# Adaptive-norm modulation in a decoder trunk on one core: one bank and one turn a block in place of two

## The chip, the cores and the metric

The kernel runs on one core of one Trainium2 chip. The metric is the device time of one execution in microseconds. Engines are named as in the profile: PE (TensorE matmul), PEld (its weight loads), DVE (VectorE), ACT (ScalarE), POOL (GpSimd), SP (SyncE, which issues the weight transfers).

## The reference

Two layers over 256 tokens of width 1024. Each layer has an attention and convolution half and an expert half, and both are modulated by a vector computed from the condition `c`:

```python
c_act = jax.nn.silu(c)
for l in range(DEPTH):
    mod = (c_act @ w_ada[l] + b_ada[l])[:, None, :]          # 6 x 1024
    sh1, sc1, g1, sh2, sc2, g2 = jnp.split(mod, 6, axis=-1)
    h = rms_norm(x) * (1.0 + sc1) + sh1
    proj = h @ w_in[l]
    ...                     # norms, rope, selected attention, convolution
    x = x + g1 * (mixed @ w_out[l])
    h2 = rms_norm(x) * (1.0 + sc2) + sh2
    x = x + g2 * peer_ffn(h2, peer_wq[l], peer_sub_keys[l], peer_u[l], peer_v[l])
```

`peer_ffn` picks 128 expert rows for each token (8 heads by 16) from a table `peer_u`, takes their dots with h2, and sums as many rows of `peer_v` with the gated coefficients. All data are f32. What this change concerns is `mod`: a vector of 1024 times a matrix of 1024 x 6144 for each layer, whose six parts of 1024 are needed in two layouts. The shifts and scales (parts 0, 1, 3, 4) scale rows of the transposed activations, so they are needed with the channel on the partition. The gates g1 and g2 (parts 2 and 5) scale columns of token-major data, so they are needed as rows, the same on all 128 partitions.

## The kernel before

The work is cut into four token blocks p = 0 to 3, layer l = p // 2 and token half t = p % 2. For each, `first(p)` has the norm, the projections, the index scores and the convolution, and `second(p)` the attention, output projection, second norm, expert queries and choice. The expert rows of block p are gathered by POOL, one indirect DMA for each of 128 rows of u and 128 of v (L625, L633), into 13 row slots. DVE takes the dots of the u rows (L1357), PE sums the v rows (L827) in four column groups of 32 output partitions. While block p is gathered, block p + 1 is worked out by the other engines. For p = 0 there is nothing to gather yet.

Weights come in pieces of 1 MB, issued by SP in the order in which PE uses them, into a ring of slots (nine at the start, four later). A slot is given back when PE has used its piece.

`plan()` writes out by hand one order of blocks (weights) and jobs (uses of a PSUM bank). The jobs go round four banks (`RING`): `open_job` waits until the bank's last user has given it back. `full[b]` and `free[b]` count.

Modulation is one block ("ada", l, j) for each part j of layer l: 12 blocks of 1024 columns, four pieces each. `ADA` says where each runs: (0, 0) and (0, 1) before everything ("pre"), (0, 2) at "S" of p = 0 behind the first attention products, (0, 3) at "mix" behind the attention, (0, 4) at "out" behind the output projection, (0, 5) in p = 1, layer 1 from the tail of p = 1 to "S" of p = 3. In each of them:

- PE opens two banks, one for each half of 512 columns. In each bank the 512 columns stand as four groups of 32 partitions by 128 columns. The bias goes in first (L694), with a one-row product of ones for the scales (L697). Then for each of the eight slices of 128 rows of w and each group there is one product: the weights are one column of the activated condition, broadcast to 32 columns, and 128 columns of w stream past (L706). That is 64 products in a block.
- ACT copies 128 x 128 of each bank to `stages` (L1084, helper `evac`), four buffers.
- PE turns each: for shifts and scales one transpose (L664, helper `turn4`), of which ACT takes every 32nd column to `modcol` (L1117). For gates it makes four products with one row of the identity broadcast (L677), of which ACT copies 128 x 512 to `g1` or `g2` (L1113).

Inside one place a block's turn comes after the next block's products (`ada_steps`), so the turns of (0, 0) run behind the products of (0, 1).

What waits for it: `hT` (ACT L1095) takes the turned normed rows (L664, from `hb`) with scale and shift of `modcol`. ACT's exponentials of the attention (L1243) are queued behind the copies of (0, 2). The turns of `hb` for the output projection are queued behind (0, 3) on PE, and those of the second norm behind (0, 4).

Of the kernel before, what the change touches and what calls it, by code (L numbers as in the profile page):

```python
# [12 lines left out]
ALU = mybir.AluOpType  # L13
# [3 lines left out]
P = 128  # L17
# [41 lines left out]
HEAD_SETS = [(0, (0, 2, 4, 6), 128), (0, (1, 3, 5, 7), 128),  # L59
             (1, (0, 2), 256), (1, (4, 6), 256), (1, (1, 3), 256), (1, (5, 7), 256)]  # L60
CHUNKS = [(0, 1), (2, 3, 4, 5)]
ROW_BLOCKS = (4, 5, 10, 11)
FIRST_DOTS = (0, 14, 30, 46)
TAP_STEPS = (24, 18)
V_GROUPS = [((4, 6), 7, (8, 9, 10), 11), ((4, 5, 6, 7), 9, (10, 11, 12), 13)]
# [14 lines left out]
def ada_steps(p, where):  # L80


    steps, turn = [], None
    for l, j in ADA.get((p, where), []):
        steps.append(("ada", l, j))
        if turn:
            steps += [("adaT", turn[0], 2 * turn[1] + i) for i in range(2)]
        turn = (l, j)
    if turn:
        steps += [("adaT", turn[0], 2 * turn[1] + i) for i in range(2)]  # L90
    return steps


def jobs_of(name):

    kind = name[0]
    if kind == "ada":
        return [("ada", name[1], 2 * name[2] + c) for c in range(2)]
    if kind == "wq":
        return [("qp",) + name[1:]]  # L100
    if kind == "wqs":
        return [("qp", name[1], 2 * name[2] + c) for c in range(2)]
    if kind == "outs":
        return [("out", name[1], c) for c in range(2)]
    if kind in PAIRS:
        return [(n, name[1]) for n in PAIRS[kind]]
    if kind == "sk":
        return [("skT", name[1], n) for n in range(4)]
    return [name]
# [11 lines left out]
def plan():  # L121
# [6 lines left out]
    def job(*name):  # L128
        seq.append(("job", name))

    def ada(p, where):
        for step in ada_steps(p, where):
            if step[0] == "ada":
                both(*step)
            else:
                job(*step)

    def both(*name):
        block(*name)
# [10 lines left out]
    for p in range(PARTS):  # L150
        l, t = divmod(p, 2)
# [72 lines left out]
def trunk(nc, x, c, positions, w_ada, b_ada, w_in, q_norm_g, k_norm_g, idx_k_ln_g, idx_k_ln_b,  # L224
# [3 lines left out]
    L = w_ada.shape[0]  # L228
# [7 lines left out]
    KT = D // P  # L236
# [36 lines left out]
    with ExitStack() as ctx:  # L273
        def sb(name, shape, dt=F32):
            return ctx.enter_context(nc.sbuf_tensor(name, shape, dt))
# [7 lines left out]
        g1 = sb("g1", [P, D])  # L283
        g2 = sb("g2", [P, D])
# [15 lines left out]
        g_raw = sb("g_raw", [8, P])  # L300
        gcol = sb("gcol", [P, 8])
        brow = sb("brow", [L * 12, 512])
        stages = sb("stages", [P, 4, P])
        modcol = sb("modcol", [P, L, 6, KT])
        ident = sb("ident", [P, P])
        iota = sb("iota", [P, 16])
# [2 lines left out]
        ones = sb("ones", [1, P])  # L309
# [7 lines left out]
        cact = sb("cact", [P, KT])  # L317
# [49 lines left out]
        full = [sem(f"bank{b}_full") for b in range(RING)]  # L367
# [72 lines left out]
        def bank(name):  # L440
            n = job_at[name]
            return n % RING, n // RING + 1

        def wait_full(eng, name):
            b, n = bank(name)
            eng.wait_ge(full[b], n)
            return ps[:, b, :]
# [135 lines left out]
        def _(pool):  # L583
# [2 lines left out]
            seq_(pool.memset(ident[:, :], 0.0))  # L586
            seq_(pool.affine_select(out=ident[:, :], in_=ident[:, :], compare_op=ALU.not_equal, fill=1.0,
                                    base=0, pattern=[[-1, P]], channel_multiplier=1))
            seq_(pool.memset(ones[:, :], 1.0), ident_made)
            small_loads(pool, 0)  # L590
            seq_(pool.iota(iota[:, :], [[1, 16]], base=0, channel_multiplier=0,
# [16 lines left out]
            o = acc[:, ct, :]  # L608
# [29 lines left out]
        def _(pe):  # L638
# [14 lines left out]
            def open_job(*name):  # L653
                next_is("job", name)
                b, n = bank(name)
                if n > 1:
                    pe.wait_ge(free[b], n - 1)
                return b, ps[:, b, :]

            def turn4(name, srcs):  # L660
                b, o = open_job(*name)
                for i, s in enumerate(srcs):
                    n = s.shape[0]
                    ins = pe.transpose(o[:, i * n:(i + 1) * n], s, ident[0:n, 0:n])  # L664
                ins.then_inc(full[b], 1)

            def ada(p, where, between=()):

                between = list(between)
                for kind, l, b_ in ada_steps(p, where):  # L670
                    if kind == "adaT":
                        st = stages[:, stage_at[(l, b_)] % 4, :]
                        pe.wait_ge(stage_ready, stage_at[(l, b_)] + 1)
                        if b_ in ROW_BLOCKS:
                            b, o = open_job("adaT", l, b_)
                            for q in range(4):
                                ins = pe.matmul(o[:, q * P:(q + 1) * P], ident[:, 32 * q:32 * q + 1].to_broadcast([P, P]),  # L677
                                                st, start=True, stop=True)
                            ins.then_inc(full[b], 1)
                        else:  # L680
                            turn4(("adaT", l, b_), [st])
                        continue
                    name = ("ada", l, b_)
                    next_is("block", name)
                    banks = [open_job(*n) for n in jobs_of(name)]
                    if (l, b_) == (0, 0):
                        pe.wait_ge(brow_landed, 16)
                    plus_one = b_ in (1, 4)
                    for cc, (b, o) in enumerate(banks):
                        r = 12 * l + 2 * b_ + cc  # L690
                        pick = ident[0:L * 12, r:r + 1]
                        for q in range(4):
                            oq = o[32 * q:32 * q + 32, 0:P]
                            pe.matmul(oq, pick.to_broadcast([L * 12, 32]), brow[:, q * P:(q + 1) * P],  # L694
                                      start=True, stop=False)
                            if plus_one:
                                pe.matmul(oq, ones[0:1, 0:32], ones[0:1, :], start=False, stop=False)  # L697
                    ws = piece(name, 0, 2, opened=True)
                    for h in range(4):
                        if h:  # L700
                            ws = piece(name, h, 2)
                        for cc, (b, o) in enumerate(banks):
                            for j in range(2):
                                k = 2 * h + j
                                for q in range(4):
                                    ins = pe.matmul(o[32 * q:32 * q + 32, 0:P], cact[:, k:k + 1].to_broadcast([P, 32]),  # L706
                                                    ws[:, j, 512 * cc + q * P:512 * cc + (q + 1) * P],
                                                    start=False, stop=k == KT - 1)
                            if h == 3:
                                ins.then_inc(full[b], 1)  # L710
                        if h < 3:
                            ins.then_inc(piece_used, 1)
                        if between:
                            between.pop(0)()

# [339 lines left out]

            stage_at = {}
            for where in STAGE_PLACES:
                for kind, l, b_ in ada_steps(*where):
                    if kind == "adaT":
                        stage_at[(l, b_)] = len(stage_at)  # L1060
            pe.wait_ge(ident_made, 1)
            pe.wait_ge(cact_made, 1)
            first(0)
# [12 lines left out]
        def _(act):  # L1076
# [3 lines left out]
            def evac(name, dst, sem_done, src=None):  # L1080

                o = wait_full(act, name)
                b, n = bank(name)
                act.copy(dst, o if src is None else src(o)).then_inc(free[b], 1)  # L1084
                if sem_done is not None:
                    act.wait_ge(free[b], n)
                    act.sem_inc(sem_done, 1)  # L1087
# [11 lines left out]
                act.sem_inc(sem_done, 1)  # L1099

            def ada(p, where):
                for kind, l, b_ in ada_steps(p, where):
                    if kind == "ada":
                        for name in jobs_of((kind, l, b_)):
                            evac(name, stages[:, n_stage[0] % 4, :], stage_ready, src=lambda o: o[:, 0:P])
                            n_stage[0] += 1
                        continue
                    name = (kind, l, b_)
                    o = wait_full(act, name)
                    b, n = bank(name)  # L1110
                    if b_ in ROW_BLOCKS:
                        g, ready = (g1, g1_ready) if b_ < 6 else (g2, g2_ready)
                        act.copy(g[:, 512 * (b_ % 2):512 * (b_ % 2) + 512], o).then_inc(free[b], 1)  # L1113
                        act.wait_ge(free[b], n)
                        act.sem_inc(ready, 1)
                    else:
                        act.copy(modcol[:, l, b_ // 2, 4 * (b_ % 2):4 * (b_ % 2) + 4], o[:, 0:P:32]).then_inc(free[b], 1)  # L1117
                        act.wait_ge(free[b], n)

            def four(o):  # L1120
# [625 lines left out]
```

## Time and profile before

| | before |
|---|---|
| time, median of 3 runs | 1787.32 us (1786.83 to 1787.33) |
| span of the profiled execution, first to last instruction | 1788.5 us |
| mean granted PE clock | 0.772 |
| PE / PEld busy | 1030.2 us / 610.5 us |
| DVE busy | 1081.7 us |
| ACT / POOL busy | 273.6 us / 1017.0 us |
| moved by DMA | 694.04 MB, mean 388 GB/s |

The profile is one execution of its own, and its span stands 1.2 us above the median of the runs. Busy times are sums over the whole span, in which engines work side by side. A matmul record's end is modelled, so that records overlap: a group of records is read by its first start, its count and its length together. Every f32 matmul leaves two records, a transpose one.

### The profile page before, as it was taken

What the parts mean: (1) busy time and instruction counts of PE and PEld (TensorE: products, weight loads), DVE (VectorE), ACT (ScalarE), POOL (GpSimd) and SP (SyncE); (2) the same over time, 40 slices, a digit from 0 to 9 for tenths busy, and PEclk for the clock granted to TensorE, in tenths of its full rate; (3) what the DMA queues carried; (4) which work ended last, traced back from release to release, by engine and by line L of the source; (5) the groups of instructions that cost most, each with busy time, mean ns of one, the idle gap of its engine ahead of it and who ended that gap; (6) DMA issues with size and microseconds to landing.
All of it is one profiled execution on the core that took longest, in us unless ns stands there. A gap on an engine that the chain in (4) does not pass through costs nothing.

```text
span 1788.5 us, 20715 instructions
## 1 busy us (share of the span) xinstructions
PE 1030.2 (58%) x7409; PEld 610.5 (34%) x7409; DVE 1081.7 (60%) x2957; ACT 273.6 (15%) x753; POOL 1017.0 (57%) x1130
## 2 busy tenths in 40 slices
PE   5989886007896579640579658840589730003554
PEld 4667665002363256530236216640226300000111
DVE  1755999896248086848524836789822969992000
ACT  2231244002100024400110002430111000000000
POOL 2611435676554564536645675467665777776774
PEclk8989988558897689855789769875689865557888
DMA  9957997999999999999999999999999999999998
GB/s 348 335 208 250 400 394 299 410 410 409 406 409 408 403 408 396 388 409 409 409 361 408 409 398 406 409 409 409 409 404 409 407 404 409 410 409 394 409 410 330
DMA packets 199416, 694.04 MB, mean 388 GB/s; under 512 B 23942, under 2 KB 23958, under 8 KB 199314
## 3 DMA queue, kind: packets, MB, share of 16 engines
q0 software_dynamic: 147776, 537.19, 75.9%
q1 hardware_dynamic: 51538, 155.54, 22.7%
q8 instruction: 59, 0.97, 0.2%
q14 instruction: 43, 0.35, 0.1%
HBM read 691.60 MB, written 1.05 MB: 387 GB/s over the span
## 4 chain that ended last, share of the span: by engine, by line
DMA 42%; PE 24%; DVE 14%; POOL 12%; issue 6%; ACT 1%; SPq 0%; DVEq 0%; ACTq 0%; POOLq 0%
DMA rows<-in_peer_v,v_at 21%; DMA rows<-in_peer_u,u_at 17%; PE ps L827 8%; DVE rows L1357 7%; POOL rows L633 7%; PE ps L782 6%; POOL rows L625 6%; DMA wring<-in_w_in 2%; PE ps L754 2%; PE ps L724 2%; DMA spread_c<-in_w_ada 1%; PE ps L770 1%; PE ps L664 1%; PE ps L706 1%; ACT hT L1095 1%
## 5 line engine op out<-in xcount | busy, mean ns | idle before, releaser
L625 POOL DMA_INDIRECT rows<-in_peer_u,u_at x512 | 482.3, 942 | 405.0 <-DVE dots L1357 228.3
L1357 DVE CUSTOM_DVE_ANT_0 rows<-rows,ps 128x1024 f32<-128x1024 f32 x512 | 611.0, 1219 | 100.8 <-DMA rows<-in_peer_u,u_at 86.8
L633 POOL DMA_INDIRECT rows<-in_peer_v,v_at x512 | 488.4, 954 | 300.1 <-PE ps L827 176.2
L827 PE MATMUL ps<-rows,spread_c 128*32 128x512 f32 x2048 | 333.9, 782 | 202.8 <-DMA rows<-in_peer_v,v_at 202.7
L664 PE MATMUL ps<-ident,coef 128*128 128x128 f32 x4 | 1.9, 476 | 401.7 <-DVE coef L1701 401.7
L827 PEld LDWEIGHTS ps<-rows,spread_c 128*32 128x32 f32 x2048 | 71.1, 129 | 407.5 <-issue 405.2
L782 PEld LDWEIGHTS ps<-hT,wring 128*128 128x128 f32 x1248 | 147.3, 198 | 26.3 <-issue 24.3
L782 PE MATMUL ps<-hT,wring 128*128 128x128 f32 x1248 | 152.6, 284 | 1.2 <-ACTq L1099 1.2
L664 PEld LDWEIGHTS ps<-ident,coef 128*128 128x128 f32 x4 | 0.7, 183 | 404.6 <-DVE coef L1701 404.6
L754 PE MATMUL ps<-wring,hT 128*128 128x512 f32 x256 | 122.7, 624 | 11.9 <-DMA wring<-in_w_in 5.9
L1129 ACT ACTIVATE diag_eq<-ident,cwT 128x128 f32<-128x128 f32 x372 | 111.7, 387 | 43.5 <-PE ps L808 42.3
L808 PE MATMUL ps<-diag_eq,hc 128*128 128x128 f32 x744 | 106.3, 310 | 20.1 <-ACT diag_eq L1129 19.7
L808 PEld LDWEIGHTS ps<-diag_eq,hc 128*128 128x128 f32 x744 | 102.1, 223 | 26.9 <-ACT diag_eq L1129 25.0
L1370 DVE TENSOR_TENSOR gy<-ps,g 128x512 f32<-128x512 f32 x8 | 5.5, 688 | 161.9 <-PE ps L827 161.8
L1567 DVE MAX8 v<-mixed_use 128x8 f32<-128x128 f32 x64 | 15.6, 285 | 113.3 <-ACTq L1087 111.4
L754 PEld LDWEIGHTS ps<-wring,hT 128*128 128x128 f32 x256 | 48.3, 199 | 74.7 <-issue 57.0
L1084 ACT COPY mixed_use<-ps 128x512 f32<-128x512 f32 x52 | 30.4, 585 | 262.4 <-PE ps L782 149.0
L706 PE MATMUL ps<-wring,cact 128*32 128x128 f32 x1216 | 51.2, 334 | 27.1 <-DMA wring<-in_w_ada 27.1
L1294 ACT ACTIVATE dots<-dots 128x128 f32<-128x128 f32 x4 | 1.2, 309 | 417.0 <-DVE dots L1357 417.0
L1666 DVE TENSOR_TENSOR gy<-ps,g 128x512 f32<-128x512 f32 x8 | 5.5, 691 | 89.9 <-PE ps L754 77.1
L706 PEld LDWEIGHTS ps<-wring,cact 128*32 128x32 f32 x1216 | 43.1, 137 | 39.7 <-DMA wring<-in_w_ada 30.1
L1095 ACT ACTIVATE hT<-ps,modcol 128x128 f32<-128x128 f32 x60 | 22.5, 456 | 145.9 <-PE ps L664 145.0
(222 smaller groups left out, 1171.2 us busy)
## 6 DMA issues: line engine op xcount, KB each, us to landing
wring<-in_w_in SPq DMA_DIRECT2D x41, 1024.0 KB, 14.2
wring<-in_w_ada SPq DMA_DIRECT2D x38, 1024.0 KB, 10.7
wring<-in_peer_wq SPq DMA_DIRECT2D x31, 1024.0 KB, 9.6
wring<-in_w_out SPq DMA_DIRECT2D x14, 1024.0 KB, 17.8
rows<-in_w_ada SPq DMA_DIRECT2D x9, 1024.0 KB, 10.5
rows<-in_peer_u,u_at POOLq DMA_INDIRECT x512, 14.4
rows<-in_peer_v,v_at POOLq DMA_INDIRECT x512, 9.8
spread_c<-in_w_in SPq DMA_DIRECT2D x3, 1024.0 KB, 11.8
```

The costliest lines, as they stand in the source:

```text
L625: pool.indirect_dma_start(row(n), None, u_rows, bass.IndirectOffsetOnAxis(ap=u_at[:, p % 2, k:k + 1], axis=0)).then_inc(row_landed[n % SLO ...
L633: pool.indirect_dma_start(row(n), None, v_rows, bass.IndirectOffsetOnAxis(ap=v_at[:, p % 2, tok:tok + 1], axis=0)).then_inc(row_landed[n % ...
L706: ins = pe.matmul(o[32 * q:32 * q + 32, 0:P], cact[:, k:k + 1].to_broadcast([P, 32]), ws[:, j, 512 * cc + q * P:512 * cc + (q + 1) * P], s ...
L724: ins = pe.matmul(o, lhs[:, 4 * h + j, :], w[:, j, :], start=h + j == 0, stop=4 * h + j == 7)
L754: ins = pe.matmul(o, lhs[:, k, :], w[:, j, 512 * cc:512 * cc + 512], start=k == 0, stop=k == KT - 1)
L782: ins = pe.matmul(o[:, i * P:(i + 1) * P], w[:, j, at:at + P], rhs[:, k, :], start=False, stop=(k, i) == (KT - 1, 3))
L808: ins = pe.matmul(o[:, cols], hc[:, ct, t * P + i:t * P + i + P], tap_diag(p, n, i - i0), start=False, stop=i == TAPS - 1)
L827: ins = pe.matmul(ps[32 * g:32 * g + 32, YB + q, :], spread_c[:, g, a, :], row(n)[:, q * 512:q * 512 + 512], start=a == 0, stop=a == 31)
L1084: act.copy(dst, o if src is None else src(o)).then_inc(free[b], 1)
L1095: ins = act.activation(hT[:, k, :], o[:, i * P:(i + 1) * P], ACT.Identity, bias=0.0 if shift is None else shift[:, k:k + 1], scale=scale[: ...
L1129: ins = act.activation(tap_diag(p, n, i - i0), ident[:, :], ACT.Copy, scale=cwT[:, ct, i:i + 1])
L1357: dve.tensor_tensor_reduce(out=row(n), in0=row(n), in1=h2_shown, scale=1.0, scalar=0.0, op0=ALU.mult, op1=ALU.add, accum_out=dots[:, k:k + ...
```

## The change

- A block has one job and one bank. Its 1024 columns are two halves of 512 (`cc`), and the four groups of 32 partitions are `g = 2 * cc + i`: group g sums the rows of w with i = 0 or 1 of each piece for half cc, 512 columns at a time. So 16 products of 512 columns in place of 64 of 128, and each half's sum lies in two groups.
- The bias is one product of 512 columns for each half, into groups 0 and 2 alone; likewise the ones.
- ACT copies 128 x 512 once to `stages`, two buffers.
- A new constant `halves` (128 x 2) has a one in column cc at the first row of the two groups of half cc. The turn adds the two sums: for shifts and scales four products whose weights are 128 columns of the stage and whose moving operand is `halves` (two columns each), of which ACT takes eight columns at once. For gates, two products with a column of `halves` broadcast to 128 as weights and 512 columns of the stage streaming, one bank for each.
- `ROW_BLOCKS` now names the parts (2, 5). Every block stays at its place of `ADA`.

```diff
-ROW_BLOCKS = (4, 5, 10, 11)
+ROW_BLOCKS = (2, 5)
...
         if turn:
-            steps += [("adaT", turn[0], 2 * turn[1] + i) for i in range(2)]
+            steps.append(("adaT",) + turn)
...
-    if kind == "ada":
-        return [("ada", name[1], 2 * name[2] + c) for c in range(2)]
+    if kind == "adaT" and name[2] in ROW_BLOCKS:
+        return [name + (c,) for c in range(2)]
...
-        stages = sb("stages", [P, 4, P])
+        stages = sb("stages", [P, 2, 512])
+        halves = sb("halves", [P, 2])
...
+            seq_(pool.tensor_tensor(halves[:, :], ident[:, 0:P:64], ident[:, 32:P:64], ALU.add))
             seq_(pool.memset(ones[:, :], 1.0), ident_made)
...
-                        if b_ in ROW_BLOCKS:
-                            b, o = open_job("adaT", l, b_)
+                        if j in ROW_BLOCKS:
+                            for cc in range(2):
+                                b, o = open_job("adaT", l, j, cc)
+                                pe.matmul(o, halves[:, cc:cc + 1].to_broadcast([P, P]), st,
+                                          start=True, stop=True).then_inc(full[b], 1)
+                        else:
+                            b, o = open_job("adaT", l, j)
                             for q in range(4):
-                                ins = pe.matmul(o[:, q * P:(q + 1) * P], ident[:, 32 * q:32 * q + 1].to_broadcast([P, P]),
-                                                st, start=True, stop=True)
+                                ins = pe.matmul(o[:, 2 * q:2 * q + 2], st[:, q * P:(q + 1) * P], halves[:, :],
+                                                start=True, stop=True)
                             ins.then_inc(full[b], 1)
-                        else:
-                            turn4(("adaT", l, b_), [st])
...
-                    banks = [open_job(*n) for n in jobs_of(name)]
+                    b, o = open_job(*name)
...
-                        pick = ident[0:L * 12, r:r + 1]
-                        for q in range(4):
-                            oq = o[32 * q:32 * q + 32, 0:P]
-                            pe.matmul(oq, pick.to_broadcast([L * 12, 32]), brow[:, q * P:(q + 1) * P],
-                                      start=True, stop=False)
-                            if plus_one:
-                                pe.matmul(oq, ones[0:1, 0:32], ones[0:1, :], start=False, stop=False)
+                        oc = o[64 * cc:64 * cc + 32, :]
+                        pe.matmul(oc, ident[0:L * 12, r:r + 1].to_broadcast([L * 12, 32]), brow[:, :],
+                                  start=True, stop=False)
+                        if j in (1, 4):
+                            pe.matmul(oc, ones[0:1, 0:32], ones[0:1, 0:1].to_broadcast([1, 512]), start=False, stop=False)
...
-                                for q in range(4):
-                                    ins = pe.matmul(o[32 * q:32 * q + 32, 0:P], cact[:, k:k + 1].to_broadcast([P, 32]),
-                                                    ws[:, j, 512 * cc + q * P:512 * cc + (q + 1) * P],
-                                                    start=False, stop=k == KT - 1)
+                                k, g = 2 * h + i, 2 * cc + i
+                                ins = pe.matmul(o[32 * g:32 * g + 32, :], cact[:, k:k + 1].to_broadcast([P, 32]),
+                                                ws[:, i, 512 * cc:512 * cc + 512], start=(h, i) == (0, 1), stop=h == 3)
...
+                        evac(name, stages[:, n_stage[0] % 2, :], stage_ready)
...
+                        act.copy(modcol[:, l, j, :].rearrange("p (c q) -> p c q", c=2),
+                                 o[:, 0:8].rearrange("p (q c) -> p c q", c=2)).then_inc(free[b], 1)
```

## Rows read from the trace of the kernel before

**Rows 1.** The page: chain that ended last, granted clock and transfer rate in 40 slices.
```profile
DMA 42%; PE 24%; DVE 14%; POOL 12%; issue 6%; ACT 1%; SPq 0%; DVEq 0%; ACTq 0%; POOLq 0%
...
PEclk8989988558897689855789769875689865557888
...
GB/s 348 335 208 250 400 394 299 410 410 409 406 409 408 403 408 396 388 409 409 409 361 408 409 398 406 409 409 409 409 404 409 407 404 409 410 409 394 409 410 330
```

**Rows 2.** Busy time by stretch (engine, records), then granted clock, DMA share, GB/s.
```profile
275.00:300.00 25.00, 13.54 (x106) 11.75 (x110) 23.18 (x43) 11.28 (x35) 9.60 (x11) 0.77 0.66 264
325.00:350.00 25.00, 0.00 (x0) 0.00 (x0) 24.05 (x39) 0.00 (x0) 17.55 (x20) 0.50 1.03 409
```

**Rows 3.** The chain in order of time, 0 to 160 us: start, us, what.
```profile
31.53 1.93 PE ps L706 x32
...
38.62 16.18 PE ps L782 x128
...
101.30 5.12 PE ps L706 x128
...
120.67 5.71 PE ps L706 x128
...
144.37 3.67 PE ps L706 x128
...
151.25 7.41 PE ps L738 x64
```

**Rows 4.** Busy time in two short stretches of (0, 2) and (0, 3).
```profile
100.93:104.34 3.41, 3.41 (x72) 2.88 (x64) 3.18 (x7) 0.00 (x0) 0.00 (x0) 0.50 0.11 14
...
121.41:124.82 3.41, 3.41 (x72) 3.15 (x68) 2.99 (x15) 0.00 (x0) 0.00 (x0) 0.50 0.32 58
```

**Rows 5.** Timeline of PE: the 72-column key product, the expert sums.
```profile
61.52 1.90 PE L880 MATMUL ps<-rows,hT 128*128 128x72 f32 x16
...
423.67 1.92 PE L827 MATMUL ps<-rows,spread_c 128*32 128x512 f32 x16
```

**Rows 6.** Timeline around (0, 4), PE and DVE.
```profile
143.25 0.44 PE L694 MATMUL ps<-brow,ident 24*32 24x128 f32 x8
...
143.49 0.42 PE L697 MATMUL ps<-ones 1*32 1x128 f32 x8
...
143.71 0.43 PE L694 MATMUL ps<-brow,ident 24*32 24x128 f32 x8
...
143.94 0.43 PE L697 MATMUL ps<-ones 1*32 1x128 f32 x8
...
144.30 1.95 PE L706 MATMUL ps<-wring,cact 128*32 128x128 f32 x64
...
147.68 0.75 DVE L1669 TENSOR_SCALAR hb<-xs,rs 128x1024 f32<-128x1024 f32 x1
...
148.59 1.04 PE L664 MATMUL ps<-ident,hb 128*128 128x128 f32 x8
```

**Rows 7.** Timeline around (0, 2), PE and ACT.
```profile
100.54 0.76 PE L694 MATMUL ps<-brow,ident 24*32 24x128 f32 x16
...
101.23 4.32 PE L706 MATMUL ps<-rows,cact 128*32 128x128 f32 x96
...
108.51 0.58 ACT L1113 COPY g<-ps 128x512 f32<-128x512 f32 x1 [0.31 <-PE ps L677]
```

**Rows 8.** Timeline behind (0, 3), DVE and PE.
```profile
125.78 0.48 DVE L1562 TENSOR_SCALAR hb<-hb,rs 128x512 f32<-128x512 f32 x1
...
126.93 1.04 PE L664 MATMUL ps<-ident,hb 128*128 128x128 f32 x8
```

**Rows 9.** Timeline of PE behind (0, 1).
```profile
33.40 1.12 PE L664 MATMUL ps<-ident,stages 128*128 128x128 f32 x4
34.30 1.91 PE L664 MATMUL ps<-ident,hb 128*128 128x128 f32 x8
```

More of the change, by code:

```diff
@@ L86, in ada_steps @@
         if turn:
-            steps += [("adaT", turn[0], 2 * turn[1] + i) for i in range(2)]
+            steps.append(("adaT",) + turn)
         turn = (l, j)
     if turn:
-        steps += [("adaT", turn[0], 2 * turn[1] + i) for i in range(2)]
+        steps.append(("adaT",) + turn)
     return steps
@@ L135, in ada @@
             else:
-                job(*step)
+                for n in jobs_of(step):
+                    job(*n)
     def both(*name):
@@ L669, in ada @@
                 between = list(between)
-                for kind, l, b_ in ada_steps(p, where):
+                for kind, l, j in ada_steps(p, where):
                     if kind == "adaT":
-                        st = stages[:, stage_at[(l, b_)] % 4, :]
-                        pe.wait_ge(stage_ready, stage_at[(l, b_)] + 1)
-                        if b_ in ROW_BLOCKS:
-                            b, o = open_job("adaT", l, b_)
+                        st = stages[:, stage_at[(l, j)] % 2, :]
+                        pe.wait_ge(stage_ready, stage_at[(l, j)] + 1)
+                        if j in ROW_BLOCKS:
[5 more added lines that the diff above has]
+                            b, o = open_job("adaT", l, j)
@@ L701, in ada @@
                             ws = piece(name, h, 2)
-                        for cc, (b, o) in enumerate(banks):
-                            for j in range(2):
-                                k = 2 * h + j
-                                for q in range(4):
-                                    ins = pe.matmul(o[32 * q:32 * q + 32, 0:P], cact[:, k:k + 1].to_broadcast([P, 32]),
-                                                    ws[:, j, 512 * cc + q * P:512 * cc + (q + 1) * P],
-                                                    start=False, stop=k == KT - 1)
[L709 to L712, printed above, removed]
+                        for cc in range(2):
+                            for i in range(2):
+                                k, g = 2 * h + i, 2 * cc + i
+                                ins = pe.matmul(o[32 * g:32 * g + 32, :], cact[:, k:k + 1].to_broadcast([P, 32]),
+                                                ws[:, i, 512 * cc:512 * cc + 512], start=(h, i) == (0, 1), stop=h == 3)
+                        ins.then_inc(full[b] if h == 3 else piece_used, 1)
                         if between:
@@ L1057, in _ @@
             for where in STAGE_PLACES:
-                for kind, l, b_ in ada_steps(*where):
-                    if kind == "adaT":
-                        stage_at[(l, b_)] = len(stage_at)
+                for kind, l, j in ada_steps(*where):
+                    if kind == "ada":
+                        stage_at[(l, j)] = len(stage_at)
             pe.wait_ge(ident_made, 1)
@@ L1101, in ada @@
             def ada(p, where):
-                for kind, l, b_ in ada_steps(p, where):
+                for kind, l, j in ada_steps(p, where):
+                    name = (kind, l, j)
                     if kind == "ada":
[L1104 to L1115, printed above, removed]
-                    else:
-                        act.copy(modcol[:, l, b_ // 2, 4 * (b_ % 2):4 * (b_ % 2) + 4], o[:, 0:P:32]).then_inc(free[b], 1)
+                        evac(name, stages[:, n_stage[0] % 2, :], stage_ready)
+                        n_stage[0] += 1
+                    elif j in ROW_BLOCKS:
+                        g, ready = (g1, g1_ready) if j == 2 else (g2, g2_ready)
+                        for cc, turned in enumerate(jobs_of(name)):
+                            evac(turned, g[:, 512 * cc:512 * cc + 512], ready)
+                    else:
+                        o = wait_full(act, name)
+                        b, n = bank(name)
+                        act.copy(modcol[:, l, j, :].rearrange("p (c q) -> p c q", c=2),
+                                 o[:, 0:8].rearrange("p (q c) -> p c q", c=2)).then_inc(free[b], 1)
                         act.wait_ge(free[b], n)
```

9 lines of the change are left out of this document (4 added, 5 removed).

## The prediction

> **What bounds the kernel now.** I read four views in this order: the page's chain and its slices, the busy times by stretch, the chain in order of time over the first 150 us, and the timeline around each modulation block on that chain.
>
> The page's chain gives 42% to DMA, 24% to PE, 14% to DVE and 12% to POOL, and from the sixth slice on the core moves some 400 to 410 GB/s in nearly every slice [rows 1]. In the middle of the first gather pass (325 to 350 us) it moves 409 GB/s, with PE idle and at its lower clock [rows 2]. There the expert rows set the pace, and a shorter or longer modulation block next to them costs nothing. The slices before that are another matter: 208 GB/s in the fourth, 250 in the fifth [rows 1]. There the gathers have not begun, since their indices need the whole first token block: norm, projections, attention, output projection, second norm, queries, choice. The chain in order of time runs through PE in that part, and all four early places of modulation stand on it: the last piece of (0, 1) with its turns at 31.5 to 35 us, (0, 2) at 101.3, (0, 3) at 120.7 and (0, 4) at 144.4 [rows 3]. (0, 0) doesn't, because (0, 1) behind it waits for its DMA. The seven later blocks run beside gathers, where the transfers or VectorE's chain of choices and dots lead. So the question is what the change does to four places in the first 150 us. A delay there moves the first gather by the same amount; up to 300 us the choices and the dots of VectorE follow each other (busy 23.18 of 25 us even where the transfers slacken), and later the transfers have no rate to spare [rows 2]. I carry it to the end at one to one.
>
> **The products themselves: no gain.** A block streams as much as before. The profile shows two records for each f32 matmul. Before, a block has 128 records of 128 columns, after it 32 records of 512. The three mid blocks took 5.12, 5.71 and 3.67 us for their 128 records [rows 3]. The spread isn't one of instructions: in 100.93 to 104.34 and in 121.41 to 124.82 PE was granted 0.50 of its clock, 1.2 GHz, and got through 72 records [rows 4]. The block (0, 4), at 2.4 GHz, needs 3.67 / 128 = 0.029 us a record, that is 0.115 for 512 columns. The expert sums already have the new form, 512 columns in four groups, and take 1.92 us for 16 records, 0.120 each [rows 5]. 32 of them are 3.84 us with two tails; without those 3.5 to 3.7. I put the difference at nothing, and keep 0.2 us either way for each block. The merged bank keeps all four groups busy as the two banks did.
>
> **The bias: slower.** Before, the bias of each bank is spread over the four groups, 128 columns each. After, each half is one product of 512 columns, and the two halves use only two of four groups. In (0, 4) the four sets of 8 records go out at 143.25, 143.49, 143.71 and 143.94, all four groups side by side though the code alternates bias and one-row product within a group; the products follow at 144.30, so 1.05 us in all [rows 6]. One record of 512 columns takes four times 128: 16 of them in four groups in 1.92 us make four turns of about 0.43 [rows 5]. After, (0, 4) has four records in each of two groups, 4 x 0.43 + 0.2 for the change to the products = 1.9 us against 1.05: **+0.9**. (0, 2) has two in each: before 0.69 (100.54 to 101.23), after 2 x 0.43 + 0.26 = 1.12: **+0.4** [rows 7]. (0, 3) likewise, partly at 1.2 GHz: **+0.5**. For (0, 0) and (0, 1) it is nothing: PE waits for the pieces of (0, 1) there, the last of them until 31.5 us; if that cover were gone it would cost 0.4 and 0.9. If the two groups don't overlap (the trace has no pair of groups, only sets of four), a plain bias needs a turn more (+0.4) and the one with the one-row product three more (+1.3). Below, overlap with the products themselves would take the whole addition away.
>
> **Copy and turn of the column blocks, (0, 1), (0, 3), (0, 4): slower.** Before, two copies of 128 x 128, the first under the last products; the turn is one transpose each, and the turns of the normed rows begin 0.55 us after the last product (148.04 to 148.59, 126.38 to 126.93) [rows 3, 6, 8]. After, one copy of 128 x 512 must wait for the whole bank: 0.1 + 0.58 + 0.05 us, 0.58 being what the same engine takes for an output of that size (the copy of g at 108.51) [rows 7]. Then come four products with 128 columns of weights and two moving columns, 8 records. The trace has none so narrow. Nearest is the 72-column key product, full rows and 128 columns of weights: 16 records in 1.90 us, 0.119 each, as much as eight 128-column ones take apiece without their tail (1.04 us with it) [rows 5, 6]. So the weight load seems to set the pace, and I take 0.95 us for 8. Sum 0.1 + 0.58 + 0.05 + 0.95 = 1.7 against 0.55: **+1.1** at each of (0, 3) and (0, 4). Both ends: 0.24 us for the 8 (at the pace of the shortest records, 16 in 143.25 to 143.71 [rows 6]) or 1.9 (that pace at 1.2 GHz).
> The Trainium skill ("TensorE: Matmul & The Clock Gate", Back-to-back issue gap) gives a matmul of 1 to 64 columns the issue floor of about 60 cycles, 25 ns. By that alone 8 records would be 0.2 us and these two places +0.4 each instead of +1.1; the 72-column row lies just outside it, and I follow the row.
>
> VectorE's normed rows don't hide this. They are ready at 126.26 in (0, 3) and at 148.43 in (0, 4), 0.7 and 0.2 us before their turns begin [rows 6, 8].
>
> At (0, 1) the clock is the lower one. Four transposes and the turns of the normed rows start 0.90 us apart (33.40 to 34.30), 0.225 a record [rows 9]. After, both blocks' turns stand there, 16 records of 0.225 = 3.6 us, less the 0.90: **+2.7**. The wider copy hides under the turns of (0, 0), which come first. Ends: 16 x 0.06 = 1.0 us for the turns (+0.1), and +4 if the later start also loses some of the granted clock.
>
> **Copy and turn of the row block (0, 2).** Before: last product 106.42 [rows 3], second g copy done 109.09, 2.67 us later; the exponentials of the first attention set are queued behind it on ScalarE [rows 7]. After: 0.1 + 0.58 + 0.05, four records of 512 columns one after another in 1.9, 0.05 and a copy of 0.58: 3.3 us, **+0.6**.
>
> **The rest.** One more addition of GpSimd on 128 x 2 ahead of the identity's semaphore, some 0.2 us, falls under the wait for the pieces of (0, 1). The fewer bank turns free nothing that a row shows PE waiting for. Slots of the ring are given back at the last piece as before; no DMA is moved past another.
>
> **Sum.** (0, 1) 2.7; (0, 2) 0.4 + 0.6 = 1.0; (0, 3) 0.5 + 1.1 = 1.6; (0, 4) 0.9 + 1.1 = 2.0. Together +7.3 us. The profiled execution's span is 1788.5 us, 1.2 over the median of the runs, so 1795.8 for a profile like it and 1787.3 + 7.3 = **1794.6** for the median.
>
> **The rivals.** A change within 0.2% (3.6 us) is about what a measurement of this kernel can't tell from none.
> 1. The bias groups don't overlap: +0.4, +0.4 and +1.3 more, 1796.7; at the lower clock 1797.5. For it: the products of one group in the old bias are adjacent in the code. Against it: the records of four groups started together all the same [rows 6]. Chance 0.12.
> 2. The two-column products run at the pace of the shortest records. Then (0, 3) and (0, 4) lose 0.7 each and (0, 1) 2.6: +3.3, 1790.6. For it, the 128-column load may be what lies hidden under 128 columns, not the pace itself; the 72-column row speaks against it. The skill's issue floor cited above points this way. Chance 0.15.
> 3. The delay is taken up later. In 275 to 300 us the core moves only 264 GB/s [rows 2]: 25 x (1 - 264/409) = 8.9 us of transfer time unused. If the dots there are partly late for other reasons, half or all of 7.3 is absorbed: 1787.3 to 1791. Against it: VectorE is busy there with the chain itself. Chance 0.10.
> 4. **Faster.** The longer records and the new turns keep PE busy enough that its clock is granted in full where it wasn't: 100.93 to 104.34, 121.41 to 124.82 [rows 4] and the stretch around 31.5 to 36. Each 3.4 us at 1.2 GHz costs half of itself, 1.7. The page's slices have 0.8, 0.9, 0.8 and 0.9 for the first four [rows 1], about 0.15 x 2 x 179 = 54 us at the lower clock, a good part of it with PE waiting; I estimate 24 us of it as PE work on the path, worth 12. It decides from 14.6 us of that work on, run at 2.4 GHz instead, and leaves the 0.2% from 22 us on; all of it would give 1782.6. The products are the same work in the same time, so little speaks for it. Chance 0.06.
>
> **How the numbers follow.** The forecast, +5 to +9 by the bounds of its own terms, has 0.57. Slower by over 0.2%: forecast 0.57, rival 1 0.12, a small part of 2: 0.70. Within: the rest of 2 and rival 3: 0.24. Faster by over 0.2%: rival 4, 0.06. The range that leaves out 2 in 10 goes from 1789.5 (rivals 2 and 3 in part) to 1798 (rival 1 at the lower clock).
>
> **What would show it.** In the profile after: the products of a block at 2.4 GHz in 3.5 to 3.7 us; bias to first product 1.9 us in (0, 4) instead of 1.05; the 128 x 512 copy of 0.58 after the last product; 8 records of the narrow turn in 0.9 to 1.0 us; the projections, now starting at 38.62, near 41.3; the first query products, now 151.25, near 158.5 [rows 3]; the same 400 to 410 GB/s behind it. It is wrong if the narrow records come every 30 ns, if the granted clock changes over the first 150 us, or if the first query products are late and the end is not.

## The result and the profile after

| | before | after |
|---|---|---|
| median | 1787.33 us (5 runs, 1786.83 to 1789.64) | 1794.45 us (5 runs, 1792.59 to 1798.07) |
| profiled span | 1788.5 us | 1796.2 us |
| ratio of times, 95% interval | | 1.0043 [1.0029, 1.0057] |

Slower by 7.1 us by the medians, by 7.7 (5 to 10) by the ratio, where +7.3 was forecast. The engines' sums hardly differ but for PEld (562.5 us instead of 610.5), and PE has 6065 records instead of 7409. From the page of the kernel after, the same three lines as [rows 1]:

```profile
DMA 40%; PE 24%; DVE 15%; POOL 13%; issue 6%; ACT 1%; SPq 0%; POOLq 0%; DVEq 0%; ACTq 0%
...
PEclk9989988557897689855789869875689875556888
...
GB/s 349 336 211 238 402 391 289 410 409 409 409 409 409 396 398 395 396 409 409 409 346 409 407 398 405 409 409 409 409 377 409 389 410 410 410 410 409 409 410 328
```

The bound is the same, including the poor slices. These are the third and the fourth (208 and 250 GB/s before, 211 and 238 after, 89 to 179 us), and not the fourth and fifth as the prediction has it; the seventh is low too (299 and 289). The first gather, at 172 us, falls at the end of the fourth, so the argument stands. The chain in order of time, to be held against [rows 3] (start, us, what):

```profile
30.13 1.06 PE ps L708 x8
...
36.84 16.19 PE ps L780 x128
...
97.12 1.71 PE ps L839 x16
...
99.81 3.62 PE ps L708 x32
...
119.14 5.33 PE ps L708 x32
...
144.36 3.61 PE ps L708 x32
...
152.29 7.41 PE ps L736 x64
```

Here is a surprise. The first query products start at 152.29 against 151.25, one microsecond later, not seven. Yet the block (0, 4) is just what was forecast. The timeline of PE around it, and ACT's one copy (answers to [rows 6]):

```profile
142.45 1.05 PE L697 MATMUL ps<-brow,ident 24*32 24x512 f32 x4
143.33 1.03 PE L700 MATMUL ps<-ones 1*32 1x512 f32 x4
144.29 1.92 PE L708 MATMUL ps<-wring,cact 128*32 128x512 f32 x16
146.03 1.90 PE L708 MATMUL ps<-rows,cact 128*32 128x512 f32 x16
148.68 1.05 PE L685 MATMUL ps<-halves,stages 128*128 128x2 f32 x8 [0.75 <-ACTq L1085]
149.59 1.07 PE L667 MATMUL ps<-ident,hb 128*128 128x128 f32 x8
...
148.00 0.59 ACT L1082 COPY stages<-ps 128x512 f32<-128x512 f32 x1 [20.02 <-PE ps L708]
```

Bias to products is 1.84 us instead of 1.05, the 32 long records take 3.61 us against 3.67 for 128 short ones, PE then stands 0.75 us for the copy, and eight two-column records fill the 0.91 us from 148.68 to 149.59, 0.114 each. From the bias to the turns of the normed rows it is 7.14 us against 5.34.

Two things hid this in the two profiles. The last piece of (0, 1), for which PE waits in both, was there 1.40 us earlier after (30.13 against 31.53); with the old form it also starts between 29.93 and 31.68 us from one profile to the next. The rest is PE's clock, which differs from execution to execution. The kernel of the experiment late_new below has the old form in all five early blocks. Here is its busy time in three stretches, with that of the kernel before in the first and the third and that of the kernel after (the last numbers are granted clock, DMA share and GB/s), in this order: before, late_new, after.

```profile
32.00:36.00 4.00, 4.00 (x40) 3.28 (x32) 0.00 (x0) 2.00 (x9) 0.00 (x0) 0.50 1.02 409
101.00:104.00 3.00, 3.00 (x60) 2.57 (x56) 2.83 (x6) 0.00 (x0) 0.00 (x0) 0.50 0.03 5
```

```profile
32.00:36.00 4.00, 3.08 (x14) 1.58 (x13) 0.00 (x0) 3.67 (x13) 0.00 (x0) 1.00 1.03 412
37.30:40.50 3.20, 3.20 (x31) 3.20 (x30) 0.00 (x0) 3.20 (x12) 0.00 (x0) 1.00 1.03 396
101.00:104.00 3.00, 1.87 (x17) 1.63 (x16) 0.92 (x3) 1.90 (x3) 0.00 (x0) 1.00 1.02 397
```

```profile
32.00:36.00 4.00, 3.92 (x22) 2.43 (x21) 0.00 (x0) 2.84 (x10) 0.00 (x0) 1.00 1.02 409
37.30:40.50 3.20, 3.20 (x17) 3.20 (x16) 0.00 (x0) 3.20 (x12) 0.00 (x0) 0.50 1.01 387
101.00:104.00 3.00, 2.38 (x24) 0.52 (x16) 2.18 (x5) 0.56 (x1) 0.00 (x0) 1.00 0.65 197
```

The execution that the forecast was read from had 1.2 GHz at 32 to 36 and at 101 to 104 us; the other two had 2.4 GHz there, and the one after 1.2 GHz in 37.3 to 40.5. So the old form can reach the same point much earlier. The timeline of PE in late_new, at the four places: last piece of (0, 1), turns, first logits, first attention transposes, bias of (0, 3), turns, bias of (0, 4), turns.

```profile
30.21 1.08 PE L700 MATMUL ps<-spread_c,cact 128*32 128x128 f32 x32 [1.48 <-DMA spread_c<-in_w_ada]
...
32.05 1.06 PE L675 MATMUL ps<-ident,hb 128*128 128x128 f32 x8
...
94.59 1.71 PE L896 MATMUL ps<-kT,mixed_use 64*128 64x128 f32 x16 [0.98 <-ACTq L1149]
...
106.36 1.08 PE L675 MATMUL ps<-ident,mixed_use 128*128 128x128 f32 x4 [3.48 <-issue]
...
113.66 1.08 PE L688 MATMUL ps<-brow,ident 24*32 24x128 f32 x16
...
121.33 1.04 PE L675 MATMUL ps<-ident,hb 128*128 128x128 f32 x8
...
137.65 0.44 PE L688 MATMUL ps<-brow,ident 24*32 24x128 f32 x8
...
142.99 1.04 PE L675 MATMUL ps<-ident,hb 128*128 128x128 f32 x8
```

The kernel after, the same places as far as they are not above:

```profile
32.93 1.07 PE L667 MATMUL ps<-ident,hb 128*128 128x128 f32 x8
...
109.92 1.09 PE L667 MATMUL ps<-ident,mixed_use 128*128 128x128 f32 x4 [3.48 <-issue]
...
117.23 1.92 PE L697 MATMUL ps<-brow,ident 24*32 24x512 f32 x4
...
126.10 1.07 PE L667 MATMUL ps<-ident,hb 128*128 128x128 f32 x8
```

| stretch | old form (late_new) | new form (after) | difference | forecast |
|---|---|---|---|---|
| (0, 1), last piece to turns | 30.21 to 32.05, 1.84 | 30.13 to 32.93, 2.80 | +0.96 | +2.7 |
| (0, 2), logits to attention transposes | 94.59 to 106.36, 11.77 | 97.12 to 109.92, 12.80 | +1.03 | +1.0 |
| (0, 3), bias to turns | 113.66 to 121.33, 7.67 | 117.23 to 126.10, 8.87 | +1.20 | +1.6 |
| (0, 4), bias to turns | 137.65 to 142.99, 5.34 | 142.45 to 149.59, 7.14 | +1.80 | +2.0 |
| sum | | | +4.99 | +7.3 |

The stretches between them are the same where the clock is (7.30 and 7.31 us from the attention transposes to the bias of (0, 3)), and 1.65 us longer after from the first turns to the logits, where it is 1.2 GHz at 37.3 to 40.5.

The row of (0, 3) is not quite one of equal clock: its products took 6.06 us in late_new (114.67 to 120.73) and 5.33 after (119.14 to 124.47), as the clock rose at different points of them. Against the kernel before, whose (0, 3) took 7.34 us, it is +1.53, and the sum 5.3. The other profiles with these forms in place agree. The new form took 12.80 us at (0, 2) in four of four, 8.87 to 8.95 at (0, 3) and 7.14 or 7.15 at (0, 4). The old form took 11.76 or 11.77 at (0, 2) in four of six and 13.38 or 13.39 in two, where the clock was low, 7.34 to 7.69 at (0, 3), and 5.34 at (0, 4) in all three where no delay was put in.

### The profile page after: what moved, and what is told of

It is laid out like the page before. It is cut to its first block, busy times and chain, and to the rows that moved or that the text cites. A ratio compares the mean times of both kernels' runs of the same rounds, so it can differ in the third digit from the quotient of the medians.

```text
span 1796.2 us, 17965 instructions
## 1 busy us (share of the span) xinstructions
PE 1036.9 (58%) x6065; PEld 562.5 (31%) x6065; DVE 1082.0 (60%) x2957; ACT 272.9 (15%) x733; POOL 1020.6 (57%) x1131
## 3 DMA queue, kind: packets, MB, share of 16 engines
HBM read 691.60 MB, written 1.05 MB: 386 GB/s over the span
## 4 chain that ended last, share of the span: by engine, by line
DMA 40%; PE 24%; DVE 15%; POOL 13%; issue 6%; ACT 1%; SPq 0%; POOLq 0%; DVEq 0%; ACTq 0%
DMA rows<-in_peer_v,v_at 20%; DMA rows<-in_peer_u,u_at 16%; PE ps L825 8%; DVE rows L1353 7%; POOL rows L636 7%; POOL rows L628 6%; PE ps L780 6%; DMA wring<-in_w_in 2%; PE ps L752 2%; PE ps L722 2%; DMA spread_c<-in_w_ada 1%; PE ps L768 1%; PE ps L708 1%; PE ps L667 1%; ACT hT L1093 1%
## 5 line engine op out<-in xcount | busy, mean ns | idle before, releaser
L780 PEld LDWEIGHTS ps<-hT,wring 128*128 128x128 f32 x1248 | 147.1, 198 | 25.5 <-issue 23.5
L1366 DVE TENSOR_TENSOR gy<-ps,g 128x512 f32<-128x512 f32 x8 | 5.5, 689 | 163.0 <-PE ps L825 162.8
L708 PE MATMUL ps<-wring,cact 128*32 128x512 f32 x304 | 51.9, 802 | 23.3 <-DMA wring<-in_w_ada 23.3
L1353 DVE DVE_READ_ACCUMULATOR2_ANT dots<- 128x1 f32 x512 | 42.3, 83 | 0.0
```

The source lines that it names most:

```text
L708: ins = pe.matmul(o[32 * g:32 * g + 32, :], cact[:, k:k + 1].to_broadcast([P, 32]), ws[:, i, 512 * cc:512 * cc + 512], start=(h, i) == (0, ...
L780: ins = pe.matmul(o[:, i * P:(i + 1) * P], w[:, j, at:at + P], rhs[:, k, :], start=False, stop=(k, i) == (KT - 1, 3))
L1353: dve.tensor_tensor_reduce(out=row(n), in0=row(n), in1=h2_shown, scale=1.0, scalar=0.0, op0=ALU.mult, op1=ALU.add, accum_out=dots[:, k:k + ...
```

## The experiments

Each kernel was timed in five rounds against the kernel before on the same chip. Microseconds below are the ratio times the median before. Since one execution differs from the next by several us, the questions were put as sums of parts.

**Half of the blocks.** A list `NEW` says which blocks have the new form; the old code stays for the others, with its own stage buffers.

```diff
+NEW = [(0, j) for j in range(5)]                    # early_new
+NEW = [(0, 5)] + [(1, j) for j in range(6)]         # late_new
...
+    if kind == "ada" and name[1:] not in NEW:
+        return [("adah", name[1], 2 * name[2] + c) for c in range(2)]
```

> Blocks (0, 0) to (0, 4) in the new form, the seven later blocks in the old one; same outputs. Theory A (the delay arises in the first 150 us and is carried to the end): the whole change, +6 to +8 us. Theory B (the first query products are only 1.0 us late, the rest arises at the later blocks themselves): +0.5 to +1.5 us. Theory C (a small early delay is made larger at later hand-overs that have no modulation in them): +3 us or more, though the first query products are only 1 us late.

> Blocks (0, 0) to (0, 4) in the old form, the seven later ones, from (0, 5) at 298 us on, in the new form; same outputs. Theory A: within 1 us of the kernel before. Theory B: +5 to +6.5 us; of it 0.9 at (0, 5), where the first slot of the ring comes free later by the slower bias. Theory C: about the same as one microsecond of delay anywhere, +2 to +6 us, with stalls at hand-overs far from any modulation block.

Measured: early_new 1794.19 against 1787.89, ratio 1.0033 [1.0020, 1.0046], +5.9 us (3.6 to 8.2). late_new 1787.37, ratio 1.0000 [0.9991, 1.0010], 0.0 us (-1.6 to +1.8). The cost is in the first 150 us, up to the 1.8 us that the interval of late_new leaves for the later blocks; theory B falls with its five to six microseconds there. In the profiles one small piece of it is to be seen: the SP queue issues its next weight transfers at 302.93 us after, behind the first piece of (0, 5), against 300.96 before, 0.85 more than the 1.12 by which that block's bias starts later. In late_new it is 3.84 us from that bias to the issue (292.49 to 296.33), against 3.00 before. Whether that delay costs anything at the end is not shown; late_new gives 0.0.

**A delay and nothing else.** Records of the bias form, over and over, in front of (0, 4).

```diff
+                    for i in range(16 if (l, b_) == (0, 4) else 0):      # 48, 112
+                        pe.matmul(banks[i // 4 % 2][1][32 * (i % 4):32 * (i % 4) + 32, 0:P],
+                                  ident[0:L * 12, 0:1].to_broadcast([L * 12, 32]), brow[:, 0:P], start=True, stop=True)
```

> The kernel before with 32 more records of 24 x 128 in front of the bias of (0, 4), some 0.9 us of PE work on the path at 143 us, and nothing else; same outputs. Theories A and B: +0.9 us at the end. Theory C: +3 us or more, or a wider spread of the runs.

> The same with 96 more records, some 2.6 us at 143 us; same outputs. Theories A and B: +2.6 us. Theory C: not in proportion to the delay, between 0 and +8 us.

> The kernel before with 224 more records of 24 x 128 in front of the bias of (0, 4), some 6.2 us of PE work on the path; same outputs. One to one: +6 us (delay_0p9 gave +3.2 and delay_2p7 +4.1, each within 2 to 2.3 us). If hand-overs later make a delay larger by a fixed amount of 2 us: +8 us or more.

Measured: 1791.71 against 1787.89, 1.0018 [1.0005, 1.0030], +3.2 us (0.9 to 5.4); 1792.90, 1.0023 [1.0012, 1.0034], +4.1 us (2.1 to 6.1); 1798.26 against 1787.83, 1.0058 [1.0041, 1.0075], +10.4 us (7.3 to 13.4). The 2.6 lies inside its interval; the 0.9 touches the edge of its own and the 6.2 lies below it. The profiles of the two larger doses say why. From the first record put in to the turns of the normed rows, first delay_2p7, then delay_6p2:

```profile
140.29 2.82 PE L690 MATMUL ps<-brow,ident 24*32 24x128 f32 x96
...
149.66 1.04 PE L664 MATMUL ps<-ident,hb 128*128 128x128 f32 x8
```

```profile
140.17 5.66 PE L690 MATMUL ps<-brow,ident 24*32 24x128 f32 x200
147.12 1.50 PE L690 MATMUL ps<-brow,ident 24*32 24x128 f32 x24 [1.29 <-issue]
...
155.79 1.04 PE L664 MATMUL ps<-ident,hb 128*128 128x128 f32 x8
```

That is 9.37 and 15.62 us where the kernel before has 5.34 [rows 6]: 4.0 and 10.3 us more, and not 2.6 and 6.2. Part of it is a stop of 1.19 us (at 147.34 in delay_2p7) and 1.29 us in which PE waited for nothing that the profile shows, part the clock, which was 0.50 at 147.1 to 150.0 in delay_6p2. Behind it, in delay_0p9 and delay_2p7, the first query products ran in part at 1.2 GHz, so that the first gather came 22.4 us after their start and not 20.8 as in before and delay_6p2. Taken from the start of the work at (0, 4) to the first gather (table below), it is 28.75 us before, 31.47 in delay_0p9 (from 140.53), 34.41 in delay_2p7 and 39.03 in delay_6p2. So the delays really given were 2.7, 5.7 and 10.3 us, and the intervals of the measured +3.2, +4.1 and +10.4 hold them. That is one to one, with one profile for each dose.

**How the delay is carried.** The first u gather and the last v gather bound the part in which the transfers set the pace. The rows of both lines in before and after (durations ns min/median/max, then first and last start):

```profile
L625 POOL DMA_INDIRECT rows<-in_peer_u,u_at x512: 932/937/1680, 172.0 to 1603.4; - x171
L633 POOL DMA_INDIRECT rows<-in_peer_v,v_at x512: 932/937/1487, 390.0 to 1773.2; - x171
```

```profile
L628 POOL DMA_INDIRECT rows<-in_peer_u,u_at x512: 935/941/1681, 173.1 to 1610.8; - x171
L636 POOL DMA_INDIRECT rows<-in_peer_v,v_at x512: 935/941/1493, 391.9 to 1779.4; - x171
```

| kernel | first gather | last gather | between |
|---|---|---|---|
| before_exp | 162.8 | 1761.6 | 1598.8 |
| late_new | 166.4 | 1767.8 | 1601.4 |
| pre_new | 171.0 | 1772.6 | 1601.6 |
| before | 172.0 | 1773.2 | 1601.2 |
| delay_0p9 | 172.0 | 1774.7 | 1602.7 |
| early_new | 172.8 | 1775.2 | 1602.4 |
| after | 173.1 | 1779.4 | 1606.3 |
| delay_2p7 | 174.7 | 1777.3 | 1602.6 |
| after_bias4 | 175.1 | 1775.0 | 1599.9 |
| after_again | 175.8 | 1777.2 | 1601.4 |
| mid_new | 176.5 | 1779.0 | 1602.5 |
| delay_6p2 | 179.2 | 1780.7 | 1601.5 |

The first gather moves over 16.4 us between these twelve executions, and the rest takes 1599.9 to 1602.7 us in ten of them. So the early part is carried one to one, and theory C falls. The profile of after is the odd one: 1606.3, five more than before. A second profile of the same kernel (after_again) has 1601.4, so the five belong to that execution; what took them is not shown. Of its +7.7 us of span only 1.1 stand at the first gather. That the spans of those two profiles agree with the forecast of 7 is luck, made of one slow early part before and one slow late part after.

**The parts of the early cost.** The same list with (0, 0), (0, 1) alone, and with (0, 2), (0, 3), (0, 4) alone.

```diff
+NEW = [(0, 0), (0, 1)]                              # pre_new
+NEW = [(0, 2), (0, 3), (0, 4)]                      # mid_new
```

> Only (0, 0) and (0, 1) in the new form; same outputs. If every new block on the path costs what its own rows show and the end follows one to one: the turns of the normed rows start 2.8 us after the last piece of (0, 1) instead of 1.85 at 2.4 GHz (+1.0 us), +2.7 where PE has the lower clock there, so +1.0 to +2 us at the end. Rival (any change to the early part costs the same few us, whatever its size): +3 to +5 us.

> Only (0, 2), (0, 3) and (0, 4) in the new form; same outputs. One to one: +1.0, +1.2 and +1.8 us as read from the traces at equal clock, together +4 us at the end; the first part's +1 and this make up the +5 to +6 us of all five. Rival: +3 to +5 us like any other change, and the two parts add up to much more than the whole.

Measured: 1790.09 against 1788.05, 1.0012 [1.0001, 1.0022], +2.1 us (0.2 to 3.9); 1793.13, 1.0030 [1.0018, 1.0043], +5.4 us (3.2 to 7.7). The two make 7.5 us, the five together 5.9. Each interval holds what the rows have for its part (1.0, and 4.0 to 4.4), and the smaller part costs less. The interval of pre_new also reaches into the 3 to 5 us of the rival, so this alone doesn't exclude it. In pre_new the profile shows the turns with PE's clock falling during them:

```profile
30.01 1.06 PE L765 MATMUL ps<-spread_c,cact 128*32 128x512 f32 x8 [1.50 <-DMA spread_c<-in_w_ada]
31.00 2.86 PE L739 MATMUL ps<-halves,stages 128*128 128x2 f32 x16
33.73 1.95 PE L675 MATMUL ps<-ident,hb 128*128 128x128 f32 x8
```

3.72 us from piece to turns: the same places took 2.77 before at 1.2 GHz throughout (31.53 to 34.30). The sixteen narrow records need 2.73 us here and 1.81 in after (31.12 to 32.93), 0.17 and 0.11 each; the 3.6 of the forecast would have needed the lower clock for all of them.

**The bias alone.** The changed kernel, with the bias and the ones again in all four groups, 256 columns each, behind the first piece's products.

```diff
-                        pe.matmul(oc, ident[0:L * 12, r:r + 1].to_broadcast([L * 12, 32]), brow[:, :],
-                                  start=True, stop=False)
...
+                            for g in range(4):
+                                r = 12 * l + 2 * j + g // 2
+                                at = 256 * (g % 2)
+                                oc = o[32 * g:32 * g + 32, at:at + 256]
+                                pe.matmul(oc, ident[0:L * 12, r:r + 1].to_broadcast([L * 12, 32]), brow[:, at:at + 256],
+                                          start=False, stop=False)
...
```

> The changed kernel with the bias and the ones spread again over all four groups (four products of 256 columns in place of two of 512), behind the first piece's products; same outputs. If the uneven bias is a real term: (0, 2) and (0, 3) 0.4 us and (0, 4) 0.9 us less, up to 0.5 us given back for the second change of tile form, -1 to -2 us against the changed kernel, so +4 to +5.5 us against the kernel before. If the bias was hidden or costs nothing: no difference from the changed kernel, +6 to +7 us.

> The changed kernel once more, unaltered, to have its ratio from as many runs of the kernel before as the experiments have, and a second profile of it. If the parts add up: +6 to +8 us (pre_new +2.1 and mid_new +5.4), and 1.5 to 2.5 us over after_bias4. If the first comparison was off: +4 to +5 us.

Measured: after_bias4 1793.28 against 1788.05, 1.0029 [1.0018, 1.0040], +5.2 us (3.2 to 7.2). after_again 1795.57 against 1787.83, 1.0039 [1.0026, 1.0053], +7.0 us (4.6 to 9.5). 1.8 us less, in the expected direction and size, but the intervals overlap, so the runs don't show it; the trace shows it on PE. PE around (0, 4) in after_bias4:

```profile
142.54 1.06 PE L701 MATMUL ps<-wring,cact 128*32 128x512 f32 x8
143.54 0.65 PE L709 MATMUL ps<-brow,ident 24*32 24x256 f32 x8
143.99 0.63 PE L712 MATMUL ps<-ones 1*32 1x256 f32 x8
144.56 1.06 PE L701 MATMUL ps<-wring,cact 128*32 128x512 f32 x8
...
149.00 1.07 PE L667 MATMUL ps<-ident,hb 128*128 128x128 f32 x8
```

6.46 us instead of 7.14, that is 0.7 less. The uneven bias is a term of its own; the 1.1 us that are left over the 5.34 of the old form are the copy and the narrow turn, the larger one.

**A gain on the same path.** One edit to the kernel before: ACT's exponentials of the first attention set no longer stand behind the copies of (0, 2).

```diff
                     evac(("kT", p), kT[:, :, t * P:(t + 1) * P], qkT_ready, src=four)
+                    exps(l, 0)
                     ada(p, "S")
...
                 for n in ns:
+                    if (p, n) != (0, 0):
+                        exps(l, n)
```

> The kernel before, with one edit that has nothing to do with the form of the block: ScalarE does the exponentials of the first attention set at p = 0 ahead of the copies of (0, 2) instead of behind them; same outputs. The path from the first logits to the bias of (0, 3) is some 3 to 4 us shorter. If a gain on the early path is carried to the end as a delay is: -3 to -4 us at the end, faster than both kernels. If the early path is taken up or made up later: no change.

Measured: 1783.95 against 1788.05, 0.9978 [0.9967, 0.9989], -3.9 us (-5.9 to -2.0): faster than both kernels. The exponentials run under the products of (0, 2), and so does the load of their table on ACT (1.28 us at 94.96), which with them makes up 2.95 (106.83 to 109.78) of the 3.48 us that PE stands before the attention transposes in after. ACT and PE in before_exp:

```profile
99.43 0.40 ACT L1239 ACTIVATE mixed_use<-mixed_use,negm 128x128 f32<-128x128 f32 x1 [3.19 <-DVE negm L1528]
...
101.19 0.64 ACT L1084 COPY stages<-ps 128x128 f32<-128x128 f32 x2
...
103.77 0.60 PE L664 MATMUL ps<-ident,mixed_use 128*128 128x128 f32 x4
...
109.27 0.72 PE L694 MATMUL ps<-brow,ident 24*32 24x128 f32 x16
```

From the first logits (94.95 there) to the bias of (0, 3) it is 14.3 us, against 19.1 in late_new (94.59 to 113.66).

## Why the prediction was right, and where it was not

- **What bounds, and one to one: right.** The cost lies in the five early blocks (+5.9, against 0.0 for the other seven), and ten of twelve profiles need the same 1600 to 1603 us behind the first gather. The seven later blocks were put down as free, and so was the giving back of slots. But for (0, 5), whose bias holds back the release of a weight slot by 0.85 us, that stands. The slices of low transfer rate were read one place too late.
- **No gain in the products: right.** 3.61 against 3.67 us at 2.4 GHz.
- **The bias: right at (0, 2) and (0, 4).** 1.84 us forecast as 1.9 in (0, 4); (0, 2) 0.98 us (98.83 to 99.81 in the chain) forecast as 1.12. In (0, 3), all at 1.2 GHz, it is 1.84 against 1.01, so +0.8 where +0.5 stood. The two groups do run side by side, so rival 1 is out.
- **Copy and turn of the column blocks: right at (0, 3) and (0, 4)**, 0.114 us for each narrow record where 0.12 was taken from the 72-column row. The hand-overs, put at 0.1 and 0.05 us without a row, came out at 0.03 and 0.09 around the copy of 0.59 (147.97 to 148.68). Two moving columns cost as much as 72 or 128, so they don't set the pace, and rival 2 is out. That the 128 columns of weights do is what fits; no run narrows the weights. The Trainium skill ("TensorE: Matmul & The Clock Gate", Back-to-back issue gap) gives 25 ns as the issue floor, and the 114 ns here stand far above it. For the load of such weights the Trainium skill ("TensorE: Matmul & The Clock Gate", LDWEIGHTS) gives columns / 1.2, which makes 107 ns as an estimate for 128, and the trace agrees with 114.
- **(0, 1): wrong, by size.** "16 records of 0.225 = 3.6 us, less the 0.90: +2.7" took 1.2 GHz at that place for a property of the kernel. It comes and goes with the execution: with the old form this place took 2.77 or 2.78 us in three profiles and 1.83 or 1.84 in four, and with the new form 2.80 in three, 2.95 (after_again) and 3.72 (pre_new), none of them at 1.2 GHz throughout. At equal clock it is +0.96, and the sum over the four places 5.0 to 5.3, not 7.3. That 1794.6 met the measured 1794.45 so closely is therefore luck in good part.
- **(0, 2): right**, 3.3 us from the last product to the end of the second copy of g (103.43 to 106.74), and +1.0 in all at equal clock.
- **What would show it: missed in part.** The projections were to start near 41.3 us and started at 36.84, the first query products near 158.5 and came at 152.29, and the end was late all the same. And the granted clock did change over the first 150 us, which the forecast had named as a sign of being wrong. The experiments say that these were bad tests, since two single executions differ there by more than the effect (166.4 and 172.0 for the first gather with the same early code).
- **The clock as a way to be faster (rival 4):** it did rise in two of the places named. late_new shows that it also does so with the old form, so nothing here lays it to the change. At (0, 2) the old form met the low clock in two of six profiles and the new form in none of four, too few to tell.

Measured is 5.9 to 7.7 us in the four comparisons (7.7, 5.9, 7.0, and 7.5 as the sum of the two parts), 5.0 to 5.3 by the rows, and 0.85 more if the slot of (0, 5) counts in full. The intervals hold both; whether the new form also costs a microsecond or two through the clock is open.

## What to carry to other kernels

Fewer and longer records don't save time where the old ones already fill all groups of the array; then look at what surrounds them, a bias that fills half the groups and a copy that can no longer start under the last products. A delay or a gain before the first gather of this transfer-bound kernel was carried to its end at one to one, and moving one set of exponentials ahead of a copy in ACT's queue gained 3.9 us (2.0 to 5.9), somewhat over half of what the form of the blocks cost. A delay put in for a test is to be read from its own trace: records meant for 6.2 us gave 10.3. Before a stretch of one profile is priced at the lower PE clock, read the same stretch in another execution of unchanged code.

## What the runs showed of the hardware

- The same early code had 1.2 GHz at 32 to 36 and 101 to 104 us in one execution and 2.4 GHz in the other; its first gather came at 172.0 and 166.4 us, 1.3 of which stand at the arrival of the last piece of (0, 1). Single runs of the kernel before ranged from 1782.2 to 1792.5 us (28 of them in the first set of experiments).
- Full-array f32 products of two columns cost 0.11 us a record at 2.4 GHz, as much as those of 72 or 128 columns.
- Two products of 512 columns in groups 0 and 2 overlap fully: four bias records start within 0.88 us and are over in 1.05.
